# MLP up products as seven block products in place of eight, in a two-layer decoder step

### What is the reference?

```python
D_FF = 4 * D_MODEL          # D_MODEL = 1024

def modulate(h, shift, scale):
    return h * (1 + scale[:, None, :]) + shift[:, None, :]

def sq_relu_mlp(h, w_up, w_down):
    return jnp.square(jax.nn.relu(h @ w_up)) @ w_down
...
            x = x + g1[:, None, :] * m
            h = modulate(rmsnorm(x, norm_ffn_g[i]), sh2, sc2)
            x = x + g2[:, None, :] * sq_relu_mlp(h, w_up[i], w_down[i])
```

### Which lines change?

The up product is done as a 2x2 block product in Winograd's form of Strassen: the rows fall into two halves of 528 columns, the inner dimension into two halves of 512, and 256 hidden channels form a unit of two halves of 128. A unit takes seven products of 128 channels by 512 by 528 (24 matmuls of 264 columns each) where eight would be needed, from sums of weight blocks (VectorE, for every unit) and sums of row blocks (VectorE, once per layer). Sums of the products give four tiles, which are squared after the relu and stored as float32 rows in an HBM scratch; after all 16 units the rows are loaded again in eight blocks of 512 channels, split into high and low parts, and multiplied by the down weights as before. The MLP's hardware loops become straight code, and many semaphores and buffers are shared or moved. In the cut diff `bh` and `bl` are the parts of the row blocks, `awh` and `awl` those of the weight blocks.

```diff
+HALF = ROWS // 2
+QR = HALF // 2
+UNITS = 16
+PRODUCTS = (1, 6, 2, 7, 5, 4, 3)
+A_SEQ = ([(0, 1), (1, 1), (0, 2), (1, 2)] + [(j, p) for j in range(2) for p in (6, 7, 5, 4, 3)]
+         + [(j, p) for j in range(2, UNITS) for p in PRODUCTS])
+A_AT = {jp: q for q, jp in enumerate(A_SEQ)}
+A_N = len(A_SEQ)
...
+        F_SHIFT = 24
+        ROW_HOME = (br[5], br[4], br[7], br[3])
...
+        def rows_scaled(dve, n, layer, i):
+            k = i % KT8
+            lo, hi = (0, HALF) if i < KT8 else (HALF, SEQ)
+            dve.scalar_tensor_tensor(out=row_home(i), in0=x[:, k, lo:hi], scalar=mod[:, layer, F_SHIFT + 8 + k, 0:1],
+                                     in1=roots(dve, n, lo, hi), op0=ALU.mult, op1=ALU.mult).then_inc(b_scaled, 1)
+
+        def rows_shifted(act, layer, i):
+            act.wait_ge(b_scaled, 16 * layer + i + 1)
+            act.activation(row_home(i), row_home(i), ACT.Identity,
+                           bias=mod[:, layer, F_SHIFT + i % KT8, 0:1]).then_inc(b_rows, 1)
+
+        def front_upper(act, layer, i):
+            act.wait_ge(b_rows, 16 * layer + i + 1)
+            act.activation(bh[1 + i // 4][:, i % 4, :], row_home(i), ACT.Copy).then_inc(bh_ready, 1)
+
+        def front_lower(dve, layer, i):
+            p = 1 + i // 4
+            dve.wait_ge(bh_ready, bl_count(layer, p, i % 4))
+            dve.tensor_tensor(bl[p][:, i % 4, :], row_home(i), bh[p][:, i % 4, :], ALU.subtract).then_inc(bl_ready, 1)
+
+        def back_upper(act, layer, p):
+
+            for a in range(2):
+                if p == 3:
+                    act.wait_ge(b_rows, 16 * layer + 16)
+                    act.wait_ge(bs_rows, 2 * layer + 2)
+                else:
+                    act.wait_ge(b_sum, 8 * layer + 2 * (5, 6, 4, 7).index(p) + a + 1)
+                r = slice(2 * a, 2 * a + 2)
+                act.activation(bh[p][:, r, :], br[p][:, r, :], ACT.Copy).then_inc(bh_ready, 1)
+
+        def back_lower(dve, layer, p):
+
+            for a in range(2):
+                r = slice(2 * a, 2 * a + 2)
+                dve.wait_ge(bh_ready, bl_count(layer, p, 2 * a))
+                dve.tensor_tensor(bl[p][:, r, :], br[p][:, r, :], bh[p][:, r, :], ALU.subtract).then_inc(bl_ready, 1)
+
+        def row_sum(dve, out, a_, b_):
+
+            for a in range(2):
+                r = slice(2 * a, 2 * a + 2)
+                dve.tensor_tensor(br[out][:, r, :], br[a_][:, r, :], br[b_][:, r, :], ALU.subtract).then_inc(b_sum, 1)
+
+        def a_slot(q):
+            return (q + 2) % 4
+
...
+        def a_block(q):
+
+            j, p = A_SEQ[q]
+            w = araw[j % 2]
+            return {1: w[:, 0:4, 0:P], 2: w[:, 4:8, 0:P], 4: w[:, 4:8, P:2 * P], 7: w[:, 0:4, P:2 * P],
+                    5: sab[:, 0], 6: sab[:, 1], 3: sab[:, 2]}[p]
...
+        def a_upper(act, layer, q, free=None):
+
+            j, p = A_SEQ[q]
+            if free is not None:
+                act.wait_ge(*free)
+            if p in (1, 2, 4):
+                a_landed(act, layer, j)
+            else:
+                act.wait_ge(as_ready, 4 * (UNITS * layer + j) + (5, 6, 7, 3).index(p) + 1)
+            act.activation(awh[a_slot(q)][:, :, :], a_block(q), ACT.Copy).then_inc(ah_ready, 1)
+
+        def a_lower(pool, layer, q):
+            pool.wait_ge(ah_ready, A_N * layer + q + 1)
+            pool.tensor_tensor(awl[a_slot(q)][:, :, :], a_block(q), awh[a_slot(q)][:, :, :],
+                               ALU.subtract).then_inc(al_ready, 1)
+
+        def psum_of(j, p):
+
+            if p in (1, 2):
+                return pair[1 if j == 1 else 0]
+            if p == 6:
+                return pair[0 if j < 2 else 1]
+            return pair[2] if p in (7, 4) else pair[3]
+
+        def a_product(pe, layer, q, free=()):
+
+            j, p = A_SEQ[q]
+            J = UNITS * layer + j
+            o = psum_of(j, p)
+            for f in free:
+                pe.wait_ge(*f)
+            if p == 1 and j >= 2:
+                pe.wait_ge(c11_read, J)
+                pe.wait_ge(u2_done, J)
+            elif p == 2:
+                pe.wait_ge(p1_copied, J + 1)
+            elif p == 6:
+                pe.wait_ge(c11_read, J + 1 if j < 2 else J)
+                if j:
+                    pe.wait_ge(u2_done, J)
+            elif p == 7:
+                if j:
+                    pe.wait_ge(c_read, 3 * J - 1)
+                else:
+                    pe.wait_ge(bs_scaled, layer + 1)
+            elif p == 5:
+                if j:
+                    pe.wait_ge(c_read, 3 * J)
+                else:
+                    pe.wait_ge(b_scaled, 16 * layer + 16)
+            elif p == 4:
+                pe.wait_ge(u3_done, J + 1)
+            elif p == 3:
+                pe.wait_ge(c_read, 3 * J + 1)
+            pe.wait_ge(al_ready, A_N * layer + q + 1)
+            more = p in (2, 3)
+            for c in range(2):
+                r = slice(c * QR, (c + 1) * QR)
+                for k in range(4):
+                    if j == 0 and c == 0 and (p < 3 or k % 2 == 0):
+                        pe.wait_ge(bl_ready, bl_count(layer, p, k))
+                    wh, wl = awh[a_slot(q)][:, k, :], awl[a_slot(q)][:, k, :]
+                    pe.matmul(o[:, c, 0:QR], wh, bh[p][:, k, r], start=(k == 0 and not more), stop=False,
+                              skip_group_check=True)
+                    pe.matmul(o[:, c, 0:QR], wh, bl[p][:, k, r], start=False, stop=False, skip_group_check=True)
+                    last = pe.matmul(o[:, c, 0:QR], wl, bh[p][:, k, r], start=False, stop=(k == 3),
+                                     skip_group_check=True)
+            last.then_inc(a_done, 1)
...
+                    def hidden_in(g):
+
+                        for stored in (c11_st, c22_st, c21_st, c12_st):
+                            sp.wait_ge(stored, 16 * (J0 + 2 * g + 2))
+                        if g < 2:
+                            sp.wait_ge(a_done, a_count(UNITS - 1, (1, 7)[g]))
+                        else:
+                            sp.wait_ge(hidl_ready, 32 * layer + 4 * (g - 1))
+                        sp.dma_start(hidr[g % 2][:, :, :], hid[512 * g:512 * (g + 1), :].rearrange(
+                            "(k p) c -> p k c", p=P)).then_inc(hidr_in[g % 2], 16)
...
                 @block.tensor
                 def _(pe):
-                    def weights(i, k):
-                        pe.wait_ge(hi_ready, i * 8 + (u0 + k + 1))
-                        pe.wait_ge(lo_ready, i * 8 + (u0 + k + 1))
-
-                    def steps(i, first):
-                        for p, (f, c) in enumerate(order_first if first else order):
-                            if c == 0:
-                                weights(i, f)
-                            if first and n_in in PHASED and p == 1:
-                                norm_spread(pe, n_in, 1)
-                            if not (first and p < 6):
-                                pe.wait_ge(up_empty, i * 12 + (h0 + p - 2))
-                            products(pe, up_bank(f, c, first)[:, 0:CW], slot(f), P, slice(0, P),
-                                     [(k, k) for k in range(KT8)], hhi, hlo, c,
-                                     ready=norm_rows(pe, split_norms[n_in]) if first and p < 6 else None
-                                     ).then_inc(up_ready, 1)
+                    norm_spread(pe, n_in, 1 if front_done else 0)
+                    for q in range(2 if front_done else 0, A_N):
+                        a_product(pe, layer, q)
+                    for g in range(FB):
                         for m in range(KT8):
                             if m % 2 == 0:
-                                weights(i, 4 + m // 2)
+                                u = u0 + 4 * g + m // 2
+                                pe.wait_ge(hi_ready, u + 1)
+                                pe.wait_ge(lo_ready, u + 1)
                             for c in range(NC):
-                                if m == 0:
-                                    pe.wait_ge(hid_ready, i * 12 + (h0 + 10 + c))
-                                pe.wait_ge(down_empty, i * 24 + (g0 + 3 * m + c - 2))
-                                products(pe, bank(3 + c)[:, 0:CW], slot(4 + m // 2), 256,
+                                if (g, m, c) == (0, 0, 0):
+                                    pe.wait_ge(u2_done, J0 + UNITS)
+                                if (g, m, c) == (0, 0, 1):
+                                    pe.wait_ge(c_read, 3 * (J0 + UNITS) - 1)
+                                if m == 0 and c == 0:
+                                    pe.wait_ge(hidl_ready, 32 * layer + 4 * g + 4)
+                                if 24 * g + 3 * m + c >= 3:
+                                    pe.wait_ge(down_empty, 24 * g + g0 + 3 * m + c - 2)
+                                products(pe, bank(3 + c)[:, 0:CW], slot(m // 2), 256,
                                          slice((m % 2) * P, (m % 2 + 1) * P), [(k, k) for k in range(4)],
```

(200 more changed lines are left out.)

458 lines of the change are left out of this document (227 added, 231 removed).

### What did one profiled run look like?

How to read it: one execution, slowest core, us unless ns; L and a number is a source line. 1 busy time by engine, 2 the same in 40 slices (tenths; PEclk the granted TensorE clock), 3 DMA queues, 4 the chain that set the end, 5 groups by cost and what they waited for, 6 DMA issues and landing times. The chain is left out here.

```text
span 2357.5 us, 37207 instructions
## 1 busy us (share of the span) xinstructions
PE 2232.9 (95%) x13836; PEld 2057.1 (87%) x13836; DVE 995.6 (42%) x2431; ACT 786.5 (33%) x1414; POOL 634.6 (27%) x387
## 2 busy tenths in 40 slices
PE   5998899689988999999999999889999999999998
PEld 4886589345588999999999999878999999999998
DVE  1524789777435433233333332456332323323323
ACT  4204578656534312212212212454122122121124
POOL 4110111257646222222222222432222222222224
PEclk8998999889999999999999999899999999999999
DMA  8454473500042111111111112101111111111112
GB/s 292 151 172 125 126 239 117 179 18 1 1 135 82 51 49 45 45 44 44 44 53 45 44 44 65 31 15 45 45 45 45 47 51 44 44 44 44 44 46 81
DMA packets 208668, 170.29 MB, mean 72 GB/s; under 512 B 14477, under 2 KB 202109, under 8 KB 208565
## 3 DMA queue, kind: packets, MB, share of 16 engines
q1 hardware_dynamic: 201917, 154.64, 21.1%
q10 hardware_dynamic: 4160, 8.65, 1.0%
q0 software_dynamic: 2496, 5.77, 0.9%
HBM read 155.85 MB, written 11.64 MB: 71 GB/s over the span
## 5 line engine op out<-in xcount | busy, mean ns | idle before, releaser
L525 PE MATMUL pair<-hhi,whi 128*128 128x352 f32 x2184 | 715.5, 328 | 31.2 <-DVE hlo L726 9.8
L526 PE MATMUL pair<-hlo,whi 128*128 128x352 f32 x2184 | 704.4, 323 | 0.0
L527 PE MATMUL pair<-hhi,wlo 128*128 128x352 f32 x2184 | 703.9, 322 | 0.0
L2187 POOL TENSOR_TENSOR wlo<-wraw,whi 128x1024 fp32r<-128x1024 f32 x127 | 304.8, 2400 | 1145.6 <-ACT whi L2132 1144.4
L525 PE MATMUL pair<-hidh,whi 128*128 128x352 f32 x1536 | 495.4, 323 | 0.0
L526 PE MATMUL pair<-hidl,whi 128*128 128x352 f32 x1536 | 492.7, 321 | 0.0
L527 PE MATMUL pair<-hidh,wlo 128*128 128x352 f32 x1536 | 492.2, 320 | 0.0
L537 DVE SCALAR_TENSOR_TENSOR x<-pair,mod,x 128x352 f32<-128x352 f32 (+1 forms) x432 | 247.3, 573 | 514.7 <-PE pair L527 513.7
L525 PEld LDWEIGHTS pair<-hhi,whi 128*128 128x128 f32 x2184 | 411.8, 189 | 42.7 <-issue 21.0
L526 PEld LDWEIGHTS pair<-hlo,whi 128*128 128x128 f32 x2184 | 412.9, 189 | 0.4
L527 PEld LDWEIGHTS pair<-hhi,wlo 128*128 128x128 f32 x2184 | 411.8, 189 | 0.5
(11 more groups left out here) (283 smaller groups left out, 1962.0 us busy)
## 6 DMA issues: line engine op xcount, KB each, us to landing
wraw<-in_w_up_dram SPq DMA_DIRECT2D x64, 512.0 KB, 3.9
wraw<-in_w_down_dram SPq DMA_DIRECT2D x64, 512.0 KB, 3.4
mraw_i<-in_w_mod_dram SPq DMA_DIRECT2D x20, 1024.0 KB, 5.8
mraw_q<-in_w_mod_dram SPq DMA_DIRECT2D x12, 1024.0 KB, 5.2
mraw<-in_w_mod_dram SPq DMA_DIRECT2D x8, 1024.0 KB, 10.0
wraw<-in_dsa_w_in_dram SPq DMA_DIRECT2D x16, 512.0 KB, 6.0
mraw_w<-in_w_mod_dram SPq DMA_DIRECT2D x8, 1024.0 KB, 5.1
wraw<-in_dsa_w_o_dram SPq DMA_DIRECT2D x16, 512.0 KB, 4.0
```

Source lines behind the costliest of these rows:

```text
L525: pe.matmul(out, a, hi[:, kr, r], start=(n == 0), stop=False)
L526: pe.matmul(out, a, lo[:, kr, r], start=False, stop=False)
L527: last = pe.matmul(out, b, hi[:, kr, r], start=False, stop=(n == len(ks) - 1))
L2187: pool.tensor_tensor(wlo[:, slot(k), :], wraw[:, slot(k), :], whi[:, slot(k), :], ALU.subtract).then_inc(lo_ready, 1)
```

### How fast was the old version?

| | |
|---|---|
| time, median of 3 runs | 2360.91 us (2360.14 to 2364.72) |
| span of the profiled execution | 2357.5 us |
| TensorE matmul busy | 2232.9 us (95%), 13836 instructions |
| TensorE weight load busy | 2057.1 us (87%) |
| VectorE, ScalarE, GpSimd busy | 42%, 33%, 27% |
| HBM read, written | 155.85 MB, 11.64 MB |

### What was predicted before the run?

TensorE was taken to bound both MLPs: -83 us for shorter up matmuls, +31 net for the starts and +4 for the switches gave -48 us, so 2313 us. It predicted 2314 us, range 2292 to 2342.

### Faster or slower?

Run time stayed within half a per cent, up by 0.45%.

The changed kernel took 2370.68 us, median of four runs (2369.23 to 2372.66), against 2360.6 us of the kernel before beside it: a ratio of 1.0045, 95% interval 1.0031 to 1.006. It is 10 us slower, and the predicted range ended at 2342 us. The profiled execution spans 2369.7 us, 12.2 us more than that of before.

The account below looks back on a forecast made before the run.

Parts of the forecast that it names:

- The forecast gain: Up stages of both layers: matmuls of 264 columns at 118 to 121 ns remove 76 to 91 us in all.
- The rival that weight loads, not columns, set the step: Up matmuls: shorter ones save nothing, 768 more cost 121 us, time about 2515 us; slower had chance 0.06.
- the size of the starts: Start of each layer's MLP: 18 us lost in layer 0, 25 in layer 1; net cost 31 us.
- the 7 us for layer 0: Layer 0's MLP start before the change: about 7 us lost, 84 matmuls in 20 us.
- priced at 2.6 to 3.2 us each: Each layer's start: four more low parts after the first, at this time each, pace TensorE.
- leaves the down products alone: Down stage of both MLPs: products unchanged by the change, with no cost of their own in the sum.
- VectorE's and GpSimd's times: Steady up unit of 20.4 us: VectorE needs about 9 us, GpSimd 8.4 us, so added work is mostly hidden.
- 2 us for a switch: Each switch from up to down: about 2 us added while the first hidden rows are read back and split.
- the scratch traffic small: HBM scratch for hidden rows: its traffic is small beside a DMA share of 0.15.

### Why was the prediction wrong?

**Main cause.** The seven shorter products saved 80 us of TensorE time, as forecast, and four places around them gave back 92: the starts of the two MLPs 50 us, the down stages 21, the switches 15, the pooling stage 6. The largest is VectorE's serial work at each start: scaling, four sums of row blocks and five splits, while TensorE has four products ready and then waits 14 us in one piece. With the sums and most splits left out, at the same number of matmuls, each start lost 17 us in place of 34, and the kernel took 2334.3 us in place of 2370.7 (the kernel before: 2360). The forecast was -48 us and the profiled executions differ by +12. Of the 60 us between, 21 are in the down stages, which stood at nothing in the forecast, 18.5 in the starts, 11 in the switches, 6 in the pooling stage, and 3 in the gain.

**Right: the gain.** The prediction took 157.9 ns for a matmul of 352 columns (a step measures 159.0) and forecast 118 to 121 ns for one of 264. Steady products stepped at 121.4 ns. The forecast gain was 76 to 91 us for both layers, and 80.2 were measured. The rival that weight loads, not columns, set the step would have made the kernel far slower; the step fell, so it is refuted.

**Wrong: the size of the starts.** The prediction named the right mechanism and put 18 us on layer 0 and 25 on layer 1, less about 12.5 that the kernel before lost there, 31 in all. Measured were 33.4 and 34.2, less 18.1: 49.5 us. What was taken off was misread as well: the 7 us for layer 0 were counted at 740 to 760 us, where the attention's output product ran, and they fit the measured 7.8 by luck; for layer 1 the count gave 5.5 and the trace gives 10.3. In layer 0 the 33.4 are 5.8 for the norm's statistics and roots between the first two pairs of products, 14.0 for the first summed operand, 6.1 where one product waited 1.0 us for its low part and the next 4.7 us for a PSUM bank that was still unread, 6.5 for three products that ran slow after a wait (the granted clock was 0.50 in the 10 us of the longest), and 1 of small gaps. The wait for the bank was not in the sum at all: the results of the first products are VectorE work too, and stand in its queue behind the last low part. Nor was the fourth of the four row sums, 2.42 us. The last four of the five low parts were priced at 2.6 to 3.2 us each; the first of these took 2.43 us, but the other three, during which GpSimd split weights, took 10.06 us together.

**Wrong: "leaves the down products alone".** The down stage kept its matmuls and lost 10.2 and 11.0 us. The hidden rows' low parts became operations of 1056 elements, two in a row, placed just where GpSimd splits a weight unit. Together they took 4.63 us, the residuals behind them came late, and TensorE stood still twice a block, 14 times a layer, which made a block 1.1 us longer. Some 2 and 3 us of the loss are something else: the first block behind each switch ran at a granted clock of 0.81 and 0.71 for 10 us. With the splits moved by one down tile, the pair took 2.42 us, the waits were gone, the down stages lost only 4.2 and 2.5 us, and the kernel took 2350.3 us, 0.4% faster than before. The prediction had added up VectorE's and GpSimd's times for each engine by itself and found both far from full; that two engines can hold each other up was not in it. The Trainium skill, "SBUF — State Buffer", section "Who interferes with whom", says that a VectorE instruction with two SBUF inputs contends with a GpSimd instruction that reads SBUF. The trace agrees: one such operation (128x1056) took 1.25 us with GpSimd idle, 2.36 on average and up to 3.47 beside it. The residual sums, which have PSUM as one input, took 0.583 us on average for 352 columns where GpSimd was at work and 0.582 where it was not.

**Wrong: 2 us for a switch.** Measured were 7.1 and 7.9. ScalarE idled 5.82 us for down weights before it touched rows that had already landed, and the four low parts took 6.89 us beside GpSimd's weight split. The prediction called the scratch traffic small, and in the steady up stage the DMA share was 0.31; but at 1116 to 1124 us, where the rows are read back and the first down weights are loaded, it was 1.0. With the first hidden rows split before the first down weights the gap fell to 5.0 us, and the low parts grew to 9.10 us as all of them then lay beside GpSimd's weight splits. That the overlap holds the 5.0 us is argued from the trace, not shown by a run.

**Open: the pooling stage.** It took 95.8 us after 89.6 with the same matmuls; the granted clock was 0.50 and then 0.72 in two windows of 10 us where it had been 0.81 and 1.00. In the other runs of kernels with the same pooling code it took 90.2 to 93.7. Why the clock came back later in the changed kernel stays open, and so does whether the change has a part in it.

**The sum.** -80 + 50 + 15 + 21 + 6 is +12 us in the profiled executions, and the medians differ by 10. With the three edits together (splits moved, switch reordered, most row operands left out) the kernel took 2314.8 us. That is close to the predicted 2314 only because work that the product needs was left out; it does not bear the prediction out.

### What carries over to other kernels?

A product scheme that saves TensorE time moves work to the engines that prepare its operands; price the first unit of a stage as a chain on the busiest of these engines, with the results that queue behind it, not only the steady unit. Where VectorE operations with two SBUF inputs met GpSimd's weight splits here, nearly the sum of both times was spent, so look at what GpSimd does in the very moment such an operation is placed. A stage whose own instructions don't change is not left alone when its operands arrive by another route.

### What did the runs show of the hardware?

The step of a float32r matmul was 159 ns for 352 columns and 121.4 ns for 264 at full clock: over the 88 columns between them 0.43 ns a column, which leaves some 9 ns that don't depend on it, with no sign of the weight load as the limit down to 264 columns.

A pair of VectorE operations with two SBUF inputs of 2.42 us and a GpSimd operation of 2.41 us that began during it took 4.63 and 3.12 us; four of 5.0 us in all and two GpSimd operations took 9.10 us. That nearly the sum of both engines' times is spent was not expected, and it decided here whether the kernel came out slower or faster than before.
